# VectorE's mask of the turned probabilities moved ahead of the softmax sum and reciprocal

## The edit

In each step the block that sums the exponentials and takes the reciprocal stands behind the masking of the turned probabilities. Nothing else differs.

```diff
                         last = (su[1], n_ % 2, nq)
                         n_ += 1
-                    if before is not None:
-                        u, k, nq = before
-                        if nrc.n >= 2:
-                            e.wait_ge(nrm, nrc.n - 1)
-                        e.wait_ge(free[u.p], u.rel)
-                        e.tensor_reduce(den[0:nq, k, 4:8], ebuf[(n_ - 1 - (sc_u is not None)) % 3][0:nq, 4:8, 0:129], mybir.AxisListType.X, ALU.add).then_inc(dsm, 1)
-                        e.wait_ge(dsm, nrc.n + 1)
-                        e.reciprocal(rden[0:nq, k, :], den[0:nq, k, :]).then_inc(rcp, 1)
-                        nrc.n += 1
                     if tu is not None:
                         c0, nq, ks, vb, vd = unit_parts(l, m, tr_u[1])
                         e.wait_ge(free[tu.p], tu.rel)
...
                             z.then_inc(s, 1)
                         nT += 1
+                    if before is not None:
+                        u, k, nq = before
+                        if nrc.n >= 2:
+                            e.wait_ge(nrm, nrc.n - 1)
+                        e.wait_ge(free[u.p], u.rel)
+                        e.tensor_reduce(den[0:nq, k, 4:8], ebuf[(n_ - 1 - (sc_u is not None)) % 3][0:nq, 4:8, 0:129], mybir.AxisListType.X, ALU.add).then_inc(dsm, 1)
+                        e.wait_ge(dsm, nrc.n + 1)
+                        e.reciprocal(rden[0:nq, k, :], den[0:nq, k, :]).then_inc(rcp, 1)
+                        nrc.n += 1
                     for dc, u in zip(os_, ous):
                         o_update(0, dc, u)
```

## What the kernel has to compute

```python
def swa_sink_attention(q, k, v, sinks):     # blocks of 128 queries, 256 keys each
    ...
    s = jnp.einsum('bnqkgd,bnskd->bnkgqs', qb, kw).astype(jnp.float32) * (HEAD_DIM ** -0.5)
    band = (si > qi) & (si <= qi + BLK)                     # keys in (t-WINDOW, t]
    ...
    s = jnp.where(mask, s, -jnp.inf)
    m = jnp.maximum(jnp.max(s, axis=-1, keepdims=True), sink)
    p = jnp.exp(s - m)
    denom = jnp.sum(p, axis=-1, keepdims=True) + jnp.exp(sink - m)
    pr = (p / denom).astype(v.dtype)
    o = jnp.einsum('bnkgqs,bnskd->bnqkgd', pr, vw)
```

## Where the time went without the edit

| | |
|---|---|
| time, median of 2 runs | 2537.3 us (2536.74 to 2537.87) |
| the profiled execution | 2536.31 us, span 2534.8 us on its slowest core (core 5) |
| busy: PE, DVE, ACT, POOL | 94%, 72%, 49%, 48% |
| mask, DVE L1386 | x82, 70.9 us; mean 883 ns, median 684, longest 2890 |
| PE waiting for L1386 (P·V, L669) | 12.4 us, 12 times, longest 1.9 |
| ACT waiting for L1386 (L990) | 21.8 us, 8 times |
| softmax sum, DVE L1376 | x68, 46.2 us |
| reciprocal, DVE L1378 | x68, 13.8 us |
| weight load issued by POOL, L1563 | x264, mean 584 ns |

### Its profile

The page is one execution under the profiler, slowest core; times in us unless marked ns, Lnnn a source line. Parts: engine busy times, 40 slices in busy tenths (PEclk is TensorE's granted clock), DMA queues, the critical chain, the costliest instruction groups (busy, mean ns, idle before and its releaser), DMA issues.

```text
span 2534.8 us, 45885 instructions; the slowest of 8 cores (2518.0 to 2534.8 us)
## 1 busy us (share of the span) xinstructions
PE 2381.2 (94%) x16262; PEld 1498.6 (59%) x16262; DVE 1837.0 (72%) x2639; ACT 1254.5 (49%) x2050; POOL 1212.3 (48%) x988
## 2 busy tenths in 40 slices
PE   2998998999999999999899999999989999999998
PEld 1555665665665655665566566666656666665655
DVE  6785794786786884857685878678686866868773
ACT  1551551641633624646464655556465554656451
POOL 4354544544553662836283557435374443626340
PEclk9999999999999999999999999999999999999999
DMA  8456565565565656663367367556635654683593
GB/s 201 79 95 100 89 111 90 92 118 89 94 107 102 103 86 109 105 115 67 55 114 128 57 112 120 103 84 110 111 56 101 113 105 85 110 163 66 94 155 91
DMA packets 69503, 258.68 MB, mean 102 GB/s; under 512 B 7328, under 2 KB 16800, under 8 KB 66208
## 3 DMA queue, kind: packets, MB, share of 16 engines
q0 software_dynamic: 56736, 237.69, 55.0%
q1 hardware_dynamic: 12544, 18.04, 2.5%
HBM read 484.98 MB, written 8.39 MB: 195 GB/s over the span
## 4 chain that ended last, share of the span: by engine, by line
PE 70%; DVE 9%; ACT 8%; issue 5%; POOL 5%; DMA 2%; DVEq 0%; ACTq 0%; SPq 0%; POOLq 0%
PE ps L756 41%; PE ps L766 14%; PE ps L628 4%; PE ps L719 3%; PE ps L779 2%; DVE ft L1457 2%; ACT ft L1089 2%; DMA wr<-w_down 2%; POOL ft L1638 2%; DVE ft L1459 2%; ACT ft L1009 1%; PE ps L500 1%; PE ps L656 1%; POOL ft L1640 1%; DVE ft L1386 1%
## 5 line engine op out<-in xcount | busy, mean ns | idle before, releaser
L756 PE MATMUL ps<-h,wr 128*128 128x342 bf16 (+6 forms) x8448 | 1289.5, 314 | 15.8 <-DVE ft L1459 12.2
L756 PEld LDWEIGHTS ps<-h,wr 128*128 128x128 bf16 x8448 | 821.7, 98 | 478.5 <-issue 40.7
L1779 POOL TENSOR_TENSOR G<-ft 128x732 bf16<-128x732 f32 (+5 forms) x264 | 445.6, 1688 | 587.7 <-DVE ft L1459 504.4
L1089 ACT ACTIVATE ft<-ps,vecs_sb 128x732 f32<-128x732 f32 (+5 forms) x528 | 490.7, 937 | 476.0 <-PE ps L756 467.6
L1457 DVE SCALAR_TENSOR_TENSOR ft<-ps,vecs_sb,ft 128x732 f32<-128x732 f32 (+5 forms) x528 | 501.9, 950 | 175.0 <-ACT ft L1089 171.5
L766 PE MATMUL ps<-G,wr 128*128 128x366 bf16 (+9 forms) x3520 | 557.6, 316 | 28.3 <-DMA wr<-w_down 19.4
L1459 DVE SCALAR_TENSOR_TENSOR ft<-ps,vecs_sb,ft 128x732 f32<-128x732 f32 (+5 forms) x528 | 503.3, 953 | 56.1 <-DVE ft L1457 1.4
L766 PEld LDWEIGHTS ps<-G,wr 128*128 128x128 bf16 x3520 | 338.0, 98 | 238.7 <-issue 61.5
L1563 POOL DMA_DIRECT2D wr<-w_up x264 | 154.2, 584 | 250.8 <-PE ps L766 239.5
L1466 DVE TENSOR_TENSOR x_sb<-ps,x_sb 128x366 f32<-128x366 f32 (+6 forms) x192 | 98.5, 521 | 221.1 <-PE ps L766 161.3
L1093 ACT ACTIVATE ft<-ft 128x732 f32<-128x732 f32 (+5 forms) x264 | 208.2, 789 | 89.4 <-DVE ft L1459 87.5
(11 more groups left out here) (101 smaller groups left out, 1939.2 us busy)
## 6 DMA issues: line engine op xcount, KB each, us to landing
wr<-w_up POOLq DMA_DIRECT2D x264, 512.0 KB, 5.8
wr<-w_down POOLq DMA_DIRECT2D x92, 704.0 KB, 7.9
sw<-w_q POOLq DMA_DIRECT2D x12, 1024.0 KB, 9.6
sw<-w_o POOLq DMA_DIRECT2D x12, 1024.0 KB, 9.7
x_sb<-xT SPq DMA_DIRECT2D x2, 2928.0 KB, 12.7
sw<-w_pool POOLq DMA_DIRECT2D x6, 512.0 KB, 8.6
x_sb<-xT SPq DMA_DIRECT2D x4, 752.0 KB, 11.5
yT<-x_sb SPq DMA_DIRECT2D x16, 170.0 KB, 4.3
```

The lines of the kernel that those rows point to most:

```text
L756: z = e.matmul(pair(u, col, col + n), lhsT=uw[:, k, gv, :], rhs=h[:, k, a:a + n], start=k == 0, stop=k == 7)
L1089: e.activation(out=F_of(i)[:, 0:W], in_=pair(u, off + 2, off + 2 + W), func=AF.Identity, bias=vcol("cb", l * 44 + fc), scale=vcol("cw", cw ...
L1779: e.tensor_tensor(G[:, j, 0:W], F_of(i)[:, 0:W], F_of(i + 1)[:, 0:W], ALU.mult).then_inc(mul, 1)
```

## Timing with the edit

The edit cost 0.62% of the run time.

The kernel became slower by a little over half a per cent: 2552.74 us median against 2536.74 us for the kernel before measured beside it, ratio 1.0062, 95% interval 1.0046 to 1.0077, that is +15.7 us (11.7 to 19.5). Both medians count every run; the ratio leaves out five slow executions of 2601 to 2850 us.

What follows compares the result with a forecast made beforehand. The prediction took TensorE as all but full in the attention steps, VectorE as much, with GpSimd deciding. Longer steps +32 us and long masks about -7 us gave +25 us: 2562 us, slower by 1%, range 2538 to 2590.

Steps and rivals of the forecast that it cites:

- The hold: In the steps, VectorE's mask does not run while GpSimd computes; issued inside the diagonal mask, it waits 0.56 us beyond it.
- The ring: Per step: normalisation 1.90, diagonal mask 2.12, mask 0.56, sum and reciprocal 0.98, restart about 0.15: 5.7 us, 6.3 with weight load.
- The step that failed in size: In some 40 attention steps, any wait lengthening VectorE's step leaves TensorE idle: on average 6.0 against 5.2 us, +32 us.
- The gain: Some 8 long masks of 2.88 us no longer meet GpSimd's normalisation; bounded by TensorE's 12.4 us of mask waits, about -7 us.
- The rival of the prediction: In steady steps the mask does not wait, TensorE's queue hides the later reciprocal, only the gain stays: 2528 us; no separate chance.

## Afterwards

### Why the prediction was right in sign and mechanism, and too high in size

The attention of a tile runs in steps, one unit's turn each; in the last of them, the drain, no scores are made any more. In each step with scores VectorE masks a unit's turned probabilities (the mask), GpSimd masks them for the other key block (the diagonal mask) and multiplies another unit with the reciprocals of its sums (the normalisation), for which it waits for VectorE's reciprocal.

**The hold is the main cause, as forecast.** The prediction read from one slow mask in the trace of before, 2.88 us, that VectorE's mask does not run while GpSimd computes, and that the change would put it inside GpSimd's diagonal mask. It did: 39 of 46 masks in steps with scores were held, the mask's records grew from 70.9 to 102.6 us in sum, and with a pass in its place that reads one tensor the same order of work took 2525.85 us, 8.6 us less than the kernel before, where the changed kernel took 15.7 us more. The Trainium skill, SBUF — State Buffer, section "Who interferes with whom", states the rule: a VectorE instruction with two inputs in SBUF contends with a GpSimd instruction that reads SBUF, and one with a single input outside the two-port modes does not; a `tensor_reduce` never does on this chip. The traces agree: the two-input mask took 1.40 and 2.03 us where it was issued inside GpSimd's diagonal mask and 0.67 where GpSimd stood idle, the one-input `tensor_reduce` 0.68 in the middle of GpSimd's 2.14 us. VectorE's update of x (L1466) speaks against the kind of operation as the cause: it is a TENSOR_TENSOR too (in f32), with one input in PSUM and one in SBUF, and in the kernel before the 15 of 128x340 that lay wholly inside a GpSimd tensor instruction took 0.505 us in the median, 13 that met none 0.512.

**The ring, as forecast.** Normalisation, diagonal mask, the rest of the mask, sum and reciprocal were to follow each other with nothing beside them: 5.7 us a step, and 6.3 where GpSimd issues a weight load too. Measured 5.57 and 6.19.

**The step that failed in size: each added wait was taken as a longer step.** The prediction took VectorE to be as full as TensorE in every step, so that some 40 steps of 6.0 us in place of 5.2 cost +32 us. The 5.2 us was a single interval, and in it and the two ahead of it TensorE was busy 5.03 us a step, VectorE 4.71. Between the first and the last row maximum of the six tiles lie 42 steps (from one unit's first row maximum to the next unit's) that the change could move; they averaged 5.49 us before and 5.92 after, +18.1 us in sum. So the level after was forecast well and the one before too low. The 31 steps of under 5.5 us went from 5.04 to 5.70 us, +20.7 in sum; the 11 longer ones, 6.76 us on average, went to 6.52, -2.6. Two of these 11 took 7.07 us before, with a mask of 2.88 or 2.89 us in them, and 6.12 after. In the 42 steps the mask's records grew by 27.9 us, and VectorE's waits for TensorE's results fell from 13.1 to 5.4 us: part of the hold went into time in which VectorE had stood waiting anyway. Over the whole kernel these waits were, in the kernel before (waiter, releaser, us in total, times, longest):

```profile
DVE x_sb L1466 <- PE ps L766: 161.3, 57, 12.1
DVE ps L1359 <- PE ps L656: 72.3, 37, 10.4
...
DVE x_sb L1329 <- PE ps L719: 34.5, 61, 1.8
```

and in the kernel after:

```profile
DVE x_sb L1466 <- PE ps L766: 151.7, 54, 11.7
DVE ps L1359 <- PE ps L656: 70.8, 31, 10.4
...
DVE x_sb L1329 <- PE ps L719: 31.7, 56, 1.8
```

These fell by 9.6, 1.5 and 2.8 us; another (L1466 behind L779) rose by 2.2. TensorE's own waits rose: for VectorE's update of x ahead of a down-projection group from 10.3 us (9 times) to 18.1 (26 times), for ScalarE's exponentials ahead of the scores from 13.7 to 24.5.

**The gain was forecast at 7 us,** from some 8 masks, taken as 2.88 us each, that would no longer run into a normalisation. Eight masks of the kernel before did take over 2 us, but only two took as much (2.88 and 2.89), in steps with scores; the other six, of 2.38 to 2.56, stand one in each drain. (A drain is a tile's stretch from its last row maximum to the FFN, in which VectorE makes both masks.) Put in the drains alone the new order took 5.3 us off them, and the kernel took 4.6 us less: near the forecast. In the changed kernel 1.9 us of it stays in the drains, and the two steps with the longest masks are 0.95 us shorter each; TensorE's waits for the mask fell from 12.4 to 6.5 us. The steps work against the drains: with the new order in the steps with scores and the old one in the drains, the drains got longer by 3.5 us or more. In the drain of the kernel before the two masks started just ahead of a normalisation and ran into it:

```profile
2327.88 0.20 DVE L1378 RECIPROCAL rden<-den 128x8 f32<-128x8 f32 x1
...
2328.10 3.26 DVE L1386 TENSOR_TENSOR ft<-ft,masks_sb 128x1024 bf16<-128x1024 bf16 x2
2328.47 2.34 POOL L1708 TENSOR_TENSOR ft<-ft,rden 128x1024 bf16<-128x1024 bf16 x1
```

Two masks in a row take 1.29 us where nothing holds them; here 3.26, and TensorE's next P·V waited 0.72 us for them.

**The rival of the prediction**, that the mask is not held, TensorE's queue hides the later reciprocal and only the gain stays, was put at 2528 us, though 2537.3 less 7 is 2530. Its condition is met by the pass with one input: nothing is held, the reciprocal is as late, and the time was 2525.85 us. So the lateness alone is hidden; the hold is not.

The sum was +32 for the steps and -7 for the long masks, +25 us. Measured were +18.0 for the steps and -1.9 for the drains; the kernel took +15.7, at 2552.74 us inside the range of 2538 to 2590.

### What to carry to other kernels

Where VectorE and GpSimd work in turns, look for VectorE instructions with two SBUF inputs whose record is longer than their median: the wait is inside the record and no list of waits shows it. Before moving such an instruction, lay its new place beside GpSimd's instructions in the timeline; 0.7 us of position decided here between 2522 us (sum, mask, reciprocal) and 2553 us (mask, sum, reciprocal). And add up what the engine idles for others in the stretch before counting an added wait in full: here 28 us of added hold made the steps 18 us longer.

### What the runs showed of the hardware that was not expected

A waiting VectorE instruction does not always get its turn between two GpSimd instructions that follow each other at once. In the kernel before nine masks were issued 0.25 us or more ahead of the end of a diagonal mask with the normalisation close behind it. Seven of them, issued 0.25 to 0.27 us ahead, got in between: they took 0.81 to 0.83 us, and the normalisation behind them was recorded with 2.34 or 2.35 us. One of them, rows of VectorE and GpSimd alone:

```profile
2313.97 2.13 POOL L1695 TENSOR_TENSOR ft<-ft,masks_sb 128x1024 bf16<-128x1024 bf16 x1
...
2315.84 0.82 DVE L1386 TENSOR_TENSOR ft<-ft,masks_sb 128x1024 bf16<-128x1024 bf16 x1
2316.07 2.35 POOL L1708 TENSOR_TENSOR ft<-ft,rden 128x1024 bf16<-128x1024 bf16 x1
2316.59 0.50 DVE L1466 TENSOR_TENSOR x_sb<-ps,x_sb 128x342 f32<-128x342 f32 x1
```

Two, issued 0.48 us ahead, did not: they took 2.88 and 2.89 us, through the rest of the diagonal mask and the whole normalisation of 1.90 us behind it. What decides between the two cases was not tested. The hold goes the other way too: in the kernel before, where the mask got in first, GpSimd's normalisation was recorded with 2.20 to 2.44 us, and with 1.90 us where no mask ran.

With the mask between the sum and the reciprocal, the step lost the 0.10 us by which the reciprocal had waited for its own sum in the kernel before (the sum ended at 2320.85, the reciprocal began at 2320.95).
